# Sample-token products of three mixers issued in pairs into two column halves of the array

## Chip, cores and metric

One Trainium2 chip, all 8 cores, the same program on each with its own share of the batch: one prompt of 2048 tokens and 16 sample sequences of 4 tokens (64 sample tokens). The metric is the device time of the slowest core in microseconds, the median over several executions.

## What is computed

One inference step of a two-layer trunk: layer 0 mixes with multi-scale retention, layer 1 with sliding-window attention; each is followed by a SwiGLU FFN, with an RMS norm before each part and residual additions. The prompt and the sample tokens go through the same weights. Cut to the products that the change touches, for the sample tokens:

```python
# retention, per head h (4 heads, key 256, value 512)
v = (hs @ w_in)[..., v columns of h];  g = (hs @ w_in)[..., g columns of h]
q, k = rope(...), rope(...) / 16
o = retention(q, k, v, state[h])            # state: 16 batches x 256 x 512
ys += (silu(g) * rms_norm(o)) @ w_out[rows of h]
# attention
ys += sink_attention(...) @ w_swa_out       # 1024 x 1024
# SwiGLU, both layers, D_FF = 2816
ys += (silu(h @ w_gate) * (h @ w_up)) @ w_ffn_out
```

## The kernel before

Everything of the activations stays in SBUF: X (17 tiles of 1024 in f32: 16 of 128 prompt tokens, the last, NT, of NS = 64 sample tokens) and HT, the normed activations transposed, in bf16. Weights stream from HBM into a ring of 24576 elements per partition (plan_weights) by GpSimd's DMA queue; the DMA that overwrites a piece waits for the last matmul that read it.

The four parts run in this order: `retention`, `ffn(0)`, `swa`, `ffn(1)`.

**Retention** loops over 4 heads, and in each over 4 groups of 4 chunks of 128 prompt tokens. Behind the q, k and g projections of the first group stands `sample_pre`: q and k of the sample tokens (proj_fm, 64 moving columns), their rotation `rope` on VectorE (six instructions each), the products v and g (proj_tm: the 64 tokens are the weights, 512 columns of w_in move, eight matmuls each), the transposes of the rotated k, the scores, and the first matmul into a pinned bank `osi` that collects the sample output over the whole head. Each chunk adds two matmuls to it (64 weight columns, 512 moving), one per half of the batch's state, and updates that state. At the end of a head `gn_elem`, `gn_tr` and `gn_out` norm, gate and transpose the sample output and multiply it with w_ret_out: two output halves of 512 columns, four matmuls each, in two banks, and one addition to X.

**FFN** loops over six groups of 4, 4, 4, 4, 3 and 3 column tiles of 128. In each, five token tiles: four of 512 prompt tokens, then the 64 sample tokens. Per tile: gate and up for each u of the G column tiles (eight matmuls each), silu on ScalarE, a product on VectorE into ab[:, u], then the output product: for each half of 512 columns, G matmuls, one per u.

**Attention** (`swa`) runs 16 blocks of 128 prompt tokens; the sample tokens' projection is put in before block 8. After the blocks, `swa` does the sample attention over the caches. There the output bank `oacc` and the bank of the denominators `dacc` are already written in two halves of partitions, with matmuls of 64 weight columns in turn for hf = 0 and 1, and the scores of two kv heads go to the two halves of the rows (64 rows each) with two banks. Then comes the output product of the sample tokens: two halves of 512 columns, eight matmuls each.

**Order of the work.** No order is written by hand. Every operation is recorded by a helper with its reads and writes, so in the profile nearly all matmuls have the line of `mm` (L698), transposes that of `tr` (L702), VectorE's additions and products that of `tt` (L715), ScalarE's work that of `act` (L708). `Prog.schedule` then plans all five queues: it keeps a modelled time for each engine, and gives each engine, in turn, the ready operation of lowest program order among those it looks at. The modelled durations are those handed to `P.op` (dur), 0.000422 us per output column for a matmul:

```python
    def mm(self, out, lhsT, rhs, start, stop, reads, writes):
        return self.P.op("pe", lambda e: e.matmul(real(out), lhsT=lhsT, rhs=rhs, start=start, stop=stop), reads, writes,
                         dur=max(0.029, self._fsz(out) * 0.000422))
```

The PSUM banks are also given out by the planner. A pinned bank holds back all later ones while it has no place:

```python
                for vb in o.vbs:
                    if vb.phys is None:
                        if vb.vid > held or place.get(vb.vid, 0) > oldest[0] + AHEAD:
                            bad = True
                            break
```

`held` is the number of the first pinned bank that no operation has used yet; `osi` is such a bank, and its first operation is the last matmul of `sample_pre`.

Of the kernel before, what the change touches and what calls it, by code (L numbers as in the profile page):

```python
# [9 lines left out]
AF = mybir.ActivationFunctionType  # L10
# [23 lines left out]
TBL_PEN = 120  # L34
EPS_T = 0.05
RESERVE = 2
AHEAD = 12
DMA_RATE = 230e3

class Op:  # L40
    __slots__ = ("eng", "emit", "deps", "idx", "sig", "sigcnt", "slot", "cnt", "is_dma", "waits", "pre_slot_wait", "seq", "dur", "tbl", "reg", "vbs", "fin", "st",
                 "know", "prio", "nbytes")

    def __init__(self, eng, emit):
        self.eng = eng
        self.emit = emit
        self.deps = []
        self.idx = -1
        self.sig = False
        self.sigcnt = 0  # L50
        self.slot = None
        self.cnt = 0
        self.is_dma = False
        self.waits = []
        self.pre_slot_wait = 0
        self.seq = 0
        self.dur = 0.3
        self.tbl = None
        self.reg = 0
        self.vbs = ()  # L60
        self.fin = 0.0
        self.st = 0.0
        self.know = None
        self.prio = 0
        self.nbytes = 0
# [44 lines left out]
class Prog:  # L110
# [138 lines left out]
    def schedule(self):  # L249
# [30 lines left out]
        free_at = [0.0] * 8  # L280
        prev_ops = [[] for _ in range(8)]
        cur_tbl = [None]
        pipe = [0.0]
        total = len(allops)
        done = 0
# [74 lines left out]
        while done < total:  # L360
            for e in ENGS:
                if dirty[e]:
                    cache[e] = decide(e)
                    dirty[e] = False
            pick = None
            for e in ENGS:
                c = cache[e]
                if c is not None and (pick is None or c[2] < pick[0]):
                    pick = (c[2], e, c[1])
            if pick is None:  # L370
                left = {e: len(cand[e]) for e in ENGS}
# [12 lines left out]
            for vb in o.vbs:  # L384
                if vb.phys is None:
                    t, b = bank_slot(vb.n, place.get(vb.vid, -1) == oldest[0])
                    vb.phys = b
                    while oldest[0] < len(vbs) and vbs[oldest[0]].phys is not None:
                        oldest[0] += 1
                    for j in range(vb.n):  # L390
                        owner[b + j] = vb
                        for q in prev_ops[b + j]:
                            if q not in o.deps:
                                o.deps.append(q)
                    dirty["pe"] = True
            if e == "act" and o.tbl is not None:
                if cur_tbl[0] != o.tbl:
                    st += 1.3
                    cur_tbl[0] = o.tbl
            if o.is_dma:  # L400
                t_eng[e] = st + (0.95 if e == "pool" else 0.1)
                s0 = max(st + 1.6, pipe[0])
                pipe[0] = s0 + o.nbytes / DMA_RATE
                fin = pipe[0] + 0.5
            else:
                t_eng[e] = st + o.dur
                fin = t_eng[e] + LAT[e]
            o.fin = fin
            o.st = st
            order[e].append(o)  # L410
            done += 1
            if e == "pe":
                regs[o.reg] -= 1
            for vb in o.vbs:
                vb.left -= 1
                vb.fin = max(vb.fin, fin)
                vb.ops.append(o)
                if vb.left == 0:
                    for j in range(vb.n):
                        owner[vb.phys + j] = None  # L420
                        free_at[vb.phys + j] = vb.fin
                        prev_ops[vb.phys + j] = list(vb.ops)
                    dirty["pe"] = True
            for s_, issue_only in succ[id(o)]:
                k = id(s_)
                tt = st + 0.1 if issue_only else (fin if s_.eng != e or o.is_dma else t_eng[e] + SAME[e])
                if tt > ready[k]:
                    ready[k] = tt
                ndep[k] -= 1
                if ndep[k] == 0:  # L430
                    heapq.heappush(cand[s_.eng], (s_.prio, s_.seq, k))
                    dirty[s_.eng] = True
# [182 lines left out]
class Builder:  # L615
# [78 lines left out]
            n *= d_  # L694
        return n

    def mm(self, out, lhsT, rhs, start, stop, reads, writes):
        return self.P.op("pe", lambda e: e.matmul(real(out), lhsT=lhsT, rhs=rhs, start=start, stop=stop), reads, writes,  # L698
                         dur=max(0.029, self._fsz(out) * 0.000422))

    def tr(self, out, in_, ident, reads, writes):
        return self.P.op("pe", lambda e: e.transpose(out=real(out), in_=in_, identity=ident), reads, writes, dur=0.06)  # L702

    _TBL = {"Silu": "silu", "Sqrt": "sqrt", "Exp": "exp", "Ln": "exp"}

# [21 lines left out]

    def cp(self, out, in_, reads, writes, eng="dve"):
        return self.P.op(eng, lambda e: e.tensor_copy(out=out, in_=real(in_)), reads, writes, dur=self._vd(out, eng))

    def recip(self, out, in_, reads, writes):
        return self.P.op("dve", lambda e: e.reciprocal(out=out, in_=real(in_)), reads, writes, dur=self._vd(out, "dve"))  # L732
# [32 lines left out]
class Mega(Builder):  # L765
# [137 lines left out]
    def retention(self, next_norm):  # L903
# [75 lines left out]
            self.act(oTg[:, :, 0:n], pb[:, 0:4, 0:n], AF.Copy, tk, ["oTg"])  # L979

        def gn_out(h, n, xt):
            yi, yk = self.bank(2)
            wo = self.W[f"ro{h}"]
            for hf in range(2):
                for ec in range(4):
                    self.mm(self.psf((yi[0], yi[1] + hf))[0:n, :], oTg[:, ec, 0:n], wo[:, ec, hf * 512:(hf + 1) * 512], ec == 0, ec == 3,
                            ["oTg", self.wkey[f"ro{h}"]], [yk[hf]])
            xv = X[0:n, xt, :]
            self.tt(xv, xv, self.psf(yi, 2)[0:n, :], ALU.add, [("X", xt)] + yk, [("X", xt)])
            if h == RH - 1 and "nonext" not in self.dbg:  # L990
                if n == 128:
                    next_norm(xt, "a")
# [4 lines left out]
        for h in range(RH):  # L997
# [12 lines left out]
            def sample_pre():  # L1010
# [3 lines left out]
                bi, bk = proj_fm(f"rk{h}", NS, SEQ, st_keys)  # L1014
                rope(bi, bk, NS, SEQ, kr_s, "kr_s", 1.0 / 16.0)
                self.tt(qd_s, qr_s, qrow[:, 128:128 + NS].unsqueeze(1).broadcast_to([128, 2, NS]), ALU.mult, ["qr_s", "qrow"], ["qd_s"])
                bi, bk = proj_tm(f"rv{h}", NS, SEQ, st_keys)
                self.act(v_s[0:NS, :], self.psf(bi)[0:NS, :], AF.Copy, bk, ["v_s"])
                bi, bk = proj_tm(f"rg{h}", NS, SEQ, st_keys)
                self.act(sg_s[0:NS, :], self.psf(bi)[0:NS, :], AF.Silu, bk, ["sg_s"])  # L1020
                ti, tk = self.bank()
                pb = self.psb(ti).rearrange("p (a b) -> p a b", a=8)
                for hf in range(2):
# [114 lines left out]
    def ffn(self, l, last, next_norm=None):  # L1138
# [13 lines left out]
        for gi, G in enumerate(FFN_GROUPS):  # L1152
            wg, wu, wo = self.W[f"fg{l}_{gi}"], self.W[f"fu{l}_{gi}"], self.W[f"fo{l}_{gi}"]
            kg, ku, ko = self.wkey[f"fg{l}_{gi}"], self.wkey[f"fu{l}_{gi}"], self.wkey[f"fo{l}_{gi}"]
            for si, (tok0, n, htk) in enumerate(tiles):
# [16 lines left out]
                for tt_ in range((n + 127) // 128):  # L1172
                    m = min(128, n - tt_ * 128)
                    xt = (tok0 // 128 + tt_) if tok0 < SEQ else NT
                    yi, yk = self.bank(2)
                    for hf in range(2):
                        for u in range(G):
                            self.mm(self.psf((yi[0], yi[1] + hf))[0:m, :], ab[:, u, tt_ * 128:tt_ * 128 + m], wo[:, u, hf * 512:(hf + 1) * 512],
                                    u == 0, u == G - 1, [(abk, u), ko], [yk[hf]])
                    xv = X[0:m, xt, :]  # L1180
                    self.mark = self.tt(xv, xv, self.psf(yi, 2)[0:m, :], ALU.add, [("X", xt)] + yk, [("X", xt)])
                    if next_norm is not None and gi == ng - 1:
                        pend_norm.append(xt)
                    if last and gi == ng - 1:
# [31 lines left out]
    def swa(self, next_norm):  # L1216
# [274 lines left out]
        self.act(dsb, dsb, AF.Ln, ["dsb"], ["dsb"])  # L1491
        self.act(dsb, dsb, AF.Exp, ["dsb"], ["dsb"], scale=-1.0)
        self.tt(o_sn, oacc.rearrange("p (a t) -> p a t", a=8), dsb, ALU.mult, ok_ + ["dsb"], ["o_sn"])
        yi, yk = self.bank(2)
        for hf in range(2):
            for cc in range(8):
                self.mm(self.psf((yi[0], hf))[0:NS, :], o_sn[:, cc, :], wso[:, cc, hf * 512:(hf + 1) * 512], cc == 0, cc == 7, ["o_sn"] + kso, [yk[hf]])
        xv = X[0:NS, NT, :]
        self.tt(xv, xv, self.psf(yi, 2)[0:NS, :], ALU.add, [("X", NT)] + yk, [("X", NT)])
        next_norm(NT)  # L1500
        self.free("scos", "ssin", "gq", "esink", "esinkp", "ones", "vn", "qT_s", "kT_s", "pn", "kc0", "kc1", "vcc0", "vcc1",
                  "kTc0", "kTc1", "pc0", "pc1", "dsb", "o_sn")
# [119 lines left out]
```

How the kernel before makes its waits and increments, by code:

```python
        def run(e, eng):  # L516
            for o in self.ops[e]:
                for (k, v) in o.waits:
                    if k[0] == "eng":
                        eng.wait_ge(self.sems[k[1]], self.ops[k[1]][v].sigcnt)
                    else:
                        eng.wait_ge(self.slot_sems[k[1]], 16 * v)
                ins = o.emit(eng)
                if o.is_dma:
                    ins.then_inc(self.slot_sems[o.slot], 16)
                elif o.sig:
                    ins.then_inc(self.sems[e], 1)
            if e == "sp":
                for s, c in final_slots.items():
                    eng.wait_ge(self.slot_sems[s], 16 * c)
```

## Time and profile before

| | us |
|---|---|
| median of 3 runs (range) | 2051.95 (2050.99 to 2052.11) |
| the profiled execution, its own time | 2049.9 |
| span of its slowest core (5) | 2048.3 |
| spans of the 8 cores | 2038.8 to 2048.3 |
| granted clock, mean, of the 8 cores | 0.983 to 0.988 |

The profile shows TensorE twice: PE is the matmul, PEld the load of weights, which overlaps it. DVE is VectorE, ACT is ScalarE, POOL is GpSimd, SP is SyncE. A shape such as 128\*64 128x512 means 128 rows and 64 columns of weights, with 512 moving columns. Successive matmuls overlap in the records: one with 512 columns has a record of 0.379 us, and the next starts 0.216 us after it. The number behind a bar is the idle time ahead of the group, with what ended it.

### The profile page before, as it was taken

The page shows a single profiled execution, that of the slowest core. Times are in us where ns is not written, and L with a number is a line of the kernel's source. Part 1 is how long each engine was busy: PE and PEld are TensorE (multiplying, and loading weights), DVE is VectorE, ACT ScalarE, POOL GpSimd, SP SyncE. Part 2 cuts the span into 40 slices and gives each one's busy share as a digit, 9 for nine tenths or more (in the row PEclk, how much of TensorE's full clock was granted, in tenths as well). Part 3 has the DMA queues.
Part 4 walks back from the last instruction along what each step waited for, and adds up shares of the span by engine and source line. Part 5 has one row for each costly group of instructions (what it writes and reads, how often), then busy time and mean ns, then how long its engine had stood idle before and what let it go on. Part 6 is the DMA issues. An engine that isn't in the chain of part 4 may idle for free.

```text
span 2048.3 us, 29990 instructions; the slowest of 8 cores (2038.8 to 2048.3 us)
## 1 busy us (share of the span) xinstructions
PE 1933.2 (94%) x10858; PEld 883.7 (43%) x10858; DVE 1095.2 (53%) x1599; ACT 721.0 (35%) x1177; POOL 251.8 (12%) x463
## 2 busy tenths in 40 slices
PE   4989999999989999999999998898989999999998
PEld 2434444444434444444444444444444444444444
DVE  3677767766667864334334466655653333333444
ACT  2655444444436661111111155655654111111111
POOL 2211100101101120000000014223221000000000
PEclk9999999999999999999999999999999999999999
DMA  9935633833653271544023224000064040330213
GB/s 185 202 120 133 149 123 104 170 101 104 142 140 103 94 147 20 79 63 62 8 39 49 29 32 62 1 1 4 1 85 55 10 63 9 54 49 14 32 42 129
DMA packets 104255, 154.18 MB, mean 75 GB/s; under 512 B 6384, under 2 KB 57072, under 8 KB 104048
## 3 DMA queue, kind: packets, MB, share of 16 engines
q0 software_dynamic: 59920, 59.91, 21.6%
q1 hardware_dynamic: 44192, 92.36, 14.1%
q8 instruction: 90, 1.47, 0.3%
q14 instruction: 53, 0.43, 0.1%
HBM read 167.47 MB, written 48.76 MB: 106 GB/s over the span
## 4 chain that ended last, share of the span: by engine, by line
PE 86%; ACT 4%; DVE 3%; issue 3%; DMA 2%; POOL 1%; DVEq 0%; ACTq 0%; POOLq 0%; SPq 0%
PE PS L698 83%; ACT R L708 4%; PE PS L702 3%; DVE R L715 2%; DVE R L725 1%; DMA R<-w_ret_in 1%; DMA R<-w_ffn_in 1%; POOL R L715 1%; DMA R<-xp 0%; DMA R<-ck 0%; POOL R L719 0%; ACT L708 0%; POOL R L199 0%; DVEq L520 0%; DVE R L732 0%
## 5 line engine op out<-in xcount | busy, mean ns | idle before, releaser
L698 PE MATMUL PS<-R 128*128 128x512 bf16 (+6 forms) x9576 | 1870.8, 352 | 66.6 <-ACT R L708 28.2
L698 PEld LDWEIGHTS PS<-R 128*128 128x128 bf16 (+2 forms) x9576 | 804.4, 99 | 1047.0 <-issue 255.0
L715 DVE TENSOR_TENSOR R<-R,PS 128x1024 f32<-128x1024 f32 (+3 forms) x509 | 479.6, 949 | 661.5 <-PE PS L698 636.1
L708 ACT ACTIVATE R<-PS 128x512 bf16<-128x512 f32 (+7 forms) x666 | 406.5, 624 | 1147.4 <-PE PS L698 1020.9
L708 ACT ACTIVATE R<-R 128x1024 bf16<-128x1024 f32 (+4 forms) x298 | 287.2, 974 | 142.6 <-DVE R L715 41.5
L715 DVE TENSOR_TENSOR R<-PS,R 128x128 bf16<-128x128 f32 (+8 forms) x270 | 178.1, 681 | 124.7 <-PE PS L702 54.9
L725 DVE SCALAR_TENSOR_TENSOR R<-PS,R 128x512 f32<-128x512 f32 (+2 forms) x228 | 140.1, 638 | 60.5 <-PE PS L698 30.0
L715 POOL TENSOR_TENSOR R<-R 128x1 f32<-128x1 f32 (+5 forms) x238 | 153.1, 651 | 113.0 <-DVE R L715 91.1
L725 DVE SCALAR_TENSOR_TENSOR R<-R,PS 128x1024 f32<-128x1024 f32 x128 | 152.5, 1216 | 19.2 <-PE PS L698 15.7
L702 PE MATMUL PS<-R 128*128 128x128 bf16 (+1 forms) x1282 | 119.6, 225 | 42.5 <-ACT R L708 27.5
L702 PEld LDWEIGHTS PS<-R 128*128 128x128 bf16 (+1 forms) x1282 | 87.2, 100 | 111.1 <-issue 90.4
L715 DVE TENSOR_TENSOR R<-R 128x512 bf16<-128x512 f32 (+6 forms) x206 | 106.2, 543 | 26.1 <-PE PS L698 11.8
L719 POOL TENSOR_SCALAR R<-R 128x1 f32<-128x1 f32 (+1 forms) x136 | 30.5, 224 | 667.3 <-ACT R L708 666.0
L199 POOL DMA_DIRECT2D R<-w_ffn_in x24 | 21.7, 906 | 629.3 <-PE PS L698 603.3
L735 DVE MEMSET R<- 128x8 bf16 (+6 forms) x81 | 12.1, 151 | 47.8 <-PE PS L698 45.4
L708 ACT ACTIVATE R<-PS,R 128x256 bf16<-128x256 bf16 (+1 forms) x68 | 31.8, 469 | 13.9 <-PE PS L702 13.8
L738 DVE TENSOR_REDUCE R<-R 128x20 f32<-128x1280 bf16 (+1 forms) x17 | 25.1, 1475 | 0.0
L199 POOL DMA_DIRECT2D R<-w_ffn_out x12 | 9.2, 764 | 101.0 <-DMA R<-w_ffn_in 59.1
L199 POOL DMA_DIRECT2D R<-w_ret_in x16 | 14.8, 926 | 49.0 <-PE PS L698 32.6
L719 DVE TENSOR_SCALAR R<-R 64x256 bf16<-64x256 bf16 x64 | 17.3, 275 | 4.0 <-ACT R L708 3.0
L708 ACT ACT_TABLE_LOAD x9 | 11.5, 1283 | 16.1 <-DMA R<-xp 8.5
L708 ACT ACTIVATION_READ_ACCUMULATOR R<-PS 128x1 f32 (+1 forms) x68 | 13.3, 195 | 0.0
(18 smaller groups left out, 53.3 us busy)
## 6 DMA issues: line engine op xcount, KB each, us to landing
R<-state SPq DMA_DIRECT2D x64, 512.0 KB, 3.9
ss_out<-R SPq DMA_DIRECT2D x64, 512.0 KB, 2.9
R<-w_ffn_in POOLq DMA_DIRECT2D x16, 1024.0 KB, 13.3
R<-xp SPq DMA_DIRECT2D x16, 512.0 KB, 12.2
R<-w_ret_in POOLq DMA_DIRECT2D x8, 1024.0 KB, 9.8
R<-w_ffn_out POOLq DMA_DIRECT2D x8, 1024.0 KB, 12.1
yp<-R SPq DMA_DIRECT2D x16, 512.0 KB, 3.3
R<-w_ffn_in POOLq DMA_DIRECT2D x8, 768.0 KB, 10.8
```

Source lines behind the costliest of these rows:

```text
L199: return e.dma_start(out=out, in_=in_, **kw)
L698: return self.P.op("pe", lambda e: e.matmul(real(out), lhsT=lhsT, rhs=rhs, start=start, stop=stop), reads, writes, dur=max(0.029, self._fs ...
L702: return self.P.op("pe", lambda e: e.transpose(out=real(out), in_=in_, identity=ident), reads, writes, dur=0.06)
L708: return self.P.op("act", lambda e: e.activation(out=real(out), in_=real(in_), func=func, **kw), reads, writes, dur=(0.38 if "accum_out" i ...
L715: return self.P.op(eng, lambda e: e.tensor_tensor(out=out, in0=real(in0), in1=real(in1), op=op), reads, writes, dur=self._vd(out, eng))
L719: return self.P.op(eng, lambda e: e.tensor_scalar(out=out, in0=real(in0), scalar1=s1, scalar2=None, op0=op0), reads, writes, dur=self._vd( ...
L725: return self.P.op(eng, lambda e: e.scalar_tensor_tensor(out=out, in0=real(in0), scalar=scalar, in1=real(in1), op0=op0, op1=op1), reads, w ...
L735: return self.P.op(eng, lambda e: e.memset(ap, val), (), writes, dur=0.1 + self._fsz(ap) / 2000.0)
L738: return self.P.op("dve", lambda e: e.tensor_reduce(out=out, in_=in_, axis=AX.X, op=op), reads, writes, dur=0.12 + self._fsz(in_) / 900.0)
```

## The change

A new helper, `pair_out`, writes both 512-column halves of an output product into one bank: columns 0 to 511 of the result into partitions 0 to 63, columns 512 to 1023 into partitions 64 to 127, with the matmuls of both halves in turn. Two additions of 64x512 then take the place of one of 64x1024. It is used for the sample tokens' output product of each retention head, of each FFN group and of the attention. The v and g products of a head are issued in turn in the same way into one bank. The planner's costs are changed with it: `par=2` halves the modelled duration of a paired matmul, a transpose counts 0.057 and not 0.06, and each operation carries its form (row and column groups of its weights), whose change adds 0.095 us to the modelled start.

```diff
+FORM_SW = 0.095
...
+            if e == "pe":
+                if o.form and last_form[0] and o.form != last_form[0]:
+                    st += FORM_SW
+                last_form[0] = o.form
...
-    def mm(self, out, lhsT, rhs, start, stop, reads, writes):
-        return self.P.op("pe", lambda e: e.matmul(real(out), lhsT=lhsT, rhs=rhs, start=start, stop=stop), reads, writes,
-                         dur=max(0.029, self._fsz(out) * 0.000422))
+    def mm(self, out, lhsT, rhs, start, stop, reads, writes, par=1):
+        o = self.P.op("pe", lambda e: e.matmul(real(out), lhsT=lhsT, rhs=rhs, start=start, stop=stop), reads, writes,
+                      dur=max(0.029, self._fsz(out) * 0.000422) / par)
+        o.form = (lhsT.shape[0] + 31) // 32 * 1000 + (self._fsz(lhsT) + 31) // 32
+        return o
...
-        return self.P.op("pe", lambda e: e.transpose(out=real(out), in_=in_, identity=ident), reads, writes, dur=0.06)
+        o = self.P.op("pe", lambda e: e.transpose(out=real(out), in_=in_, identity=ident), reads, writes, dur=0.057)
+        o.form = (in_.shape[0] + 31) // 32 * 1000 + 4
+        return o
...
+    def pair_out(self, xt, wchunks, reads_of, lhs_of, nk):
+        bi, bk = self.bank(1)
+        for i in range(nk):
+            for hf in range(2):
+                self.mm(self.psf(bi)[hf * NS:(hf + 1) * NS, :], lhs_of(i), wchunks(i)[:, hf * 512:(hf + 1) * 512], i == 0, i == nk - 1,
+                        reads_of(i), bk, par=2)
+        o = None
+        for hf in range(2):
+            xv = self.X[0:NS, xt, hf * 512:(hf + 1) * 512]
+            o = self.tt(xv, xv, self.psf(bi)[hf * NS:(hf + 1) * NS, :], ALU.add, [("X", xt)] + bk, [("X", xt)])
+        return o
...
         def gn_out(h, n, xt):
+            if n == NS:
+                self.pair_out(xt, lambda i: wo[:, i, :], lambda i: ["oTg", self.wkey[f"ro{h}"]], lambda i: oTg[:, i, 0:n], 4)
+            else:
...
-                bi, bk = proj_tm(f"rv{h}", NS, SEQ, st_keys)
+                bi, bk = self.bank(1)
+                for dc in range(8):
+                    for q, wn in enumerate((f"rv{h}", f"rg{h}")):
+                        self.mm(self.psf(bi)[q * NS:(q + 1) * NS, :], HT[:, dc, SEQ:SEQ + NS], self.W[wn][:, dc, :], dc == 0, dc == 7,
+                                [self.wkey[wn]] + st_keys, bk, par=2)
                 self.act(v_s[0:NS, :], self.psf(bi)[0:NS, :], AF.Copy, bk, ["v_s"])
-                bi, bk = proj_tm(f"rg{h}", NS, SEQ, st_keys)
-                self.act(sg_s[0:NS, :], self.psf(bi)[0:NS, :], AF.Silu, bk, ["sg_s"])
+                self.act(sg_s[0:NS, :], self.psf(bi)[NS:2 * NS, :], AF.Silu, bk, ["sg_s"])
...
+                    if m == NS:
+                        self.mark = self.pair_out(xt, lambda u: wo[:, u, :], lambda u: [(abk, u), ko], lambda u: ab[:, u, 0:NS], G)
+                    else:
...
+        self.pair_out(NT, lambda i: wso[:, i, :], lambda i: ["o_sn"] + kso, lambda i: o_sn[:, i, :], 8)
         next_norm(NT)
```

## Rows read from the trace of the kernel before

**Rows 1.** The page: busy time by engine; shares of the last chain.

```profile
PE 1933.2 (94%) x10858; PEld 883.7 (43%) x10858; DVE 1095.2 (53%) x1599; ACT 721.0 (35%) x1177; POOL 251.8 (12%) x463
...
PE 86%; ACT 4%; DVE 3%; issue 3%; DMA 2%; POOL 1%; DVEq 0%; ACTq 0%; POOLq 0%; SPq 0%
```

**Rows 2.** Busy by stretch: its length, the engines, clock, DMA share, GB/s.

```profile
225.00:397.00 172.00, 166.06 (x851) 70.99 (x850) 119.93 (x211) 77.81 (x134) 18.38 (x39) 1.00 0.49 128
578.00:762.00 184.00, 171.25 (x945) 76.50 (x944) 132.80 (x222) 111.28 (x182) 30.28 (x72) 0.97 0.44 118
843.00:1190.00 347.00, 346.51 (x1824) 159.65 (x1824) 135.37 (x155) 45.80 (x86) 14.40 (x19) 1.00 0.38 53
1245.00:1550.00 305.00, 269.22 (x1930) 130.64 (x1931) 179.06 (x275) 174.43 (x259) 96.76 (x147) 0.94 0.19 27
1578.00:2049.00 471.00, 463.59 (x2447) 213.51 (x2444) 186.01 (x209) 55.38 (x107) 10.12 (x12) 1.00 0.25 46
```

**Rows 3.** Groups by shape on TensorE: 64 weight columns, 512 moving ones.

```profile
L698 PE MATMUL PS<-R 128*64 128x512 bf16 x352 | 92.8, 386 | 3.4 <-DVE R L715 2.1 <-ACT R L708 0.8
```

**Rows 4.** Groups by shape: one FFN output block, head 2's v and g.

```profile
L698 PE MATMUL PS<-R 128*64 128x512 bf16 x8 | 1.9, 382 | 0.0
...
L698 PE MATMUL PS<-R 128*64 128x512 bf16 x16 | 3.6, 380 | 0.0
```

**Rows 5.** Column-half pairs (timeline, then groups), then one row-half pair (timeline).

```profile
1548.83 0.23 PE L698 MATMUL PS<-R 128*64 128x128 bf16 x2
...
L698 PE MATMUL PS<-R 128*64 128x16 bf16 x16 | 0.4, 179 | 0.0
L698 PE MATMUL PS<-R 128*64 128x128 bf16 x2 | 0.2, 223 | 0.0
...
1529.41 0.39 PE L698 MATMUL PS<-R 64*128 64x512 bf16 x2
```

**Rows 6.** Timeline behind the first FFN's last sample block.

```profile
1245.57 4.37 PE L698 MATMUL PS<-R 128*64 128x512 bf16 x19 [1.90 <-DVE R L715]
...
1247.63 0.95 POOL L199 DMA_DIRECT2D R<-w_ffn_in  x1 [1.17 <-PE PS L698]
...
1249.29 1.15 ACT L708 ACTIVATE R<-R 128x1024 bf16<-128x1024 f32 x1 [3.55 <-POOL R L715]
```

**Rows 7.** VectorE's groups by shape: the sample additions, and half the width.

```profile
L715 DVE TENSOR_TENSOR R<-R,PS 64x1024 f32<-64x1024 f32 x17 | 20.6, 1212 | 20.1 <-PE PS L698 20.1
...
L715 DVE TENSOR_TENSOR R<-R 64x512 bf16<-64x512 f32 x2 | 1.3, 674 | 0.0
```

**Rows 8.** Head 4's start: first and last of the chain on VectorE, then timeline.

```profile
573.56 0.54 DVE R L725
...
588.51 0.24 DVE R L715
...
588.88 0.28 PE L702 MATMUL PS<-R 128*64 128x128 bf16 x2 [2.35 <-DVE R L715]
```

**Rows 9.** Timeline: last rotation and k transposes, head 2, then head 1.

```profile
240.80 0.23 DVE L715 TENSOR_TENSOR R<-R 128x64 bf16<-128x64 f32 x1
...
241.86 0.28 PE L702 MATMUL PS<-R 128*64 128x128 bf16 x2
...
55.12 0.23 DVE L715 TENSOR_TENSOR R<-R 128x64 bf16<-128x64 f32 x1
...
55.68 0.28 PE L702 MATMUL PS<-R 128*64 128x128 bf16 x2
```

**Rows 10.** Busy by stretch: the same sample work, head 2 and head 4.

```profile
241.86:245.09 3.23, 2.59 (x16) 1.14 (x15) 0.69 (x3) 1.43 (x3) 0.00 (x0) 1.00 0.36 50
588.88:594.19 5.31, 4.66 (x15) 1.64 (x15) 0.69 (x3) 0.94 (x2) 0.00 (x0) 0.51 0.06 10
```

**Rows 11.** TensorE's groups, 1190 to 1550 us, with the waits before them.

```profile
L698 PE MATMUL PS<-R 128*128 128x512 bf16 (+4 forms) x1725 | 294.1, 326 | 26.0 <-ACT R L708 16.3 <-DVE R L732 6.8 <-DVE R L715 2.2
L702 PE MATMUL PS<-R 128*128 128x128 bf16 (+1 forms) x565 | 51.8, 228 | 11.8 <-ACT R L708 6.8 <-DVE R L715 4.5
```

More of the change, by code:

```diff
@@ L40 @@
 class Op:
-    __slots__ = ("eng", "emit", "deps", "idx", "sig", "sigcnt", "slot", "cnt", "is_dma", "waits", "pre_slot_wait", "seq", "dur", "tbl", "reg", "vbs", "fin", "st",
+    __slots__ = ("eng", "emit", "deps", "idx", "sig", "sigcnt", "slot", "cnt", "is_dma", "waits", "pre_slot_wait", "seq", "dur", "tbl", "reg", "vbs", "fin", "st", "form",
                  "know", "prio", "nbytes")
@@ L62, in __init__ @@
         self.st = 0.0
+        self.form = 0
         self.know = None
@@ L282, in schedule @@
         cur_tbl = [None]
+        last_form = [0]
         pipe = [0.0]
@@ L981, in gn_out @@
         def gn_out(h, n, xt):
-            yi, yk = self.bank(2)
             wo = self.W[f"ro{h}"]
[L984 to L989, printed above, removed]
+            if n == NS:
+                self.pair_out(xt, lambda i: wo[:, i, :], lambda i: ["oTg", self.wkey[f"ro{h}"]], lambda i: oTg[:, i, 0:n], 4)
+            else:
+                yi, yk = self.bank(2)
+                for hf in range(2):
+                    for ec in range(4):
+                        self.mm(self.psf((yi[0], yi[1] + hf))[0:n, :], oTg[:, ec, 0:n], wo[:, ec, hf * 512:(hf + 1) * 512], ec == 0, ec == 3,
+                                ["oTg", self.wkey[f"ro{h}"]], [yk[hf]])
+                xv = X[0:n, xt, :]
+                self.tt(xv, xv, self.psf(yi, 2)[0:n, :], ALU.add, [("X", xt)] + yk, [("X", xt)])
             if h == RH - 1 and "nonext" not in self.dbg:
@@ L1174, in ffn @@
                     xt = (tok0 // 128 + tt_) if tok0 < SEQ else NT
[L1175 to L1179, printed above, removed]
-                    xv = X[0:m, xt, :]
-                    self.mark = self.tt(xv, xv, self.psf(yi, 2)[0:m, :], ALU.add, [("X", xt)] + yk, [("X", xt)])
+                    xv = X[0:m, xt, :]
+                    if m == NS:
+                        self.mark = self.pair_out(xt, lambda u: wo[:, u, :], lambda u: [(abk, u), ko], lambda u: ab[:, u, 0:NS], G)
+                    else:
+                        yi, yk = self.bank(2)
+                        for hf in range(2):
+                            for u in range(G):
+                                self.mm(self.psf((yi[0], yi[1] + hf))[0:m, :], ab[:, u, tt_ * 128:tt_ * 128 + m], wo[:, u, hf * 512:(hf + 1) * 512],
+                                        u == 0, u == G - 1, [(abk, u), ko], [yk[hf]])
+                        self.mark = self.tt(xv, xv, self.psf(yi, 2)[0:m, :], ALU.add, [("X", xt)] + yk, [("X", xt)])
                     if next_norm is not None and gi == ng - 1:
@@ L1493, in swa @@
         self.tt(o_sn, oacc.rearrange("p (a t) -> p a t", a=8), dsb, ALU.mult, ok_ + ["dsb"], ["o_sn"])
[L1494 to L1499, printed above, removed]
+        self.pair_out(NT, lambda i: wso[:, i, :], lambda i: ["o_sn"] + kso, lambda i: o_sn[:, i, :], 8)
         next_norm(NT)
```

## The prediction

> **What bounds the kernel now.** I read the page first: TensorE is busy for 94% of the span, and the chain that ended last lies on it for 86% [rows 1]. Then the busy time stretch by stretch, because these shares are averages over three different cases [rows 2]. In the FFN stretches TensorE hardly ever rests: 346.51 of 347 us in the first, 463.59 of 471 us in the second, which holds the end. A nanosecond saved there is a nanosecond off the end. A retention head is nearly so (166.06 of 172 us in the second head), but the last head has 171.25 of 184 us at a mean clock of 0.97. The attention stretch has 269.22 of 305 us at 0.94. Third, TensorE's matmuls by shape: 352 of them [rows 3] have 64 columns of weights and 512 moving columns. From the code, 128 of them are the per-batch state products of retention (4 heads x 16 x 2) and 24 the sample front of attention; neither is touched. The other 200 are what the diff pairs: 64 for v and g, 32 for the retention output, 88 in the two FFNs, 16 in the attention output. Last I read the timeline around each kind of block, since what stands behind a block decides whether its saving survives.
>
> **What a pair costs.** A block of the changed kind runs at one matmul per 0.216 us: eight take 1.9 us together with a mean record of 382 ns (0.379 + 7 x 0.216 = 1.89), and sixteen take 3.6 us [rows 4]. Does the array run two column halves at once? The attention sample part already issues such pairs. Two matmuls of 64 weight columns and 128 moving ones, one into each half of one bank, have records of 0.223 us by the group [rows 5], and both together fill 0.23 us, at full clock; one after the other, the second would add its 128 columns, 0.054 us (a quarter of the 0.216 that 512 take). Sixteen matmuls of 16 columns in such pairs, each with weights of its own, fill 0.4 us. With 512 columns only row halves show it: two fill 0.39 us, the length of a single record [rows 5]. So I take 0.216 us for a pair. Its two weight loads I take as hidden, since the sixteen small matmuls had sixteen of them within their 0.4 us. Bounds: nothing saved (0.432 us a pair) and all of it. 100 pairs x 0.216 = 21.6 us of TensorE time is the most that can come off. The two form switches at a block's edges are there before and after; I price them at nothing.
>
> TensorE: Matmul & The Clock Gate, part 3 of the Trainium skill, speaks for less: three column tiles of 32 gave 2.38 times, 0.79 of the ideal. By that page's ratio a pair would take 0.273 us, the sum below would be an estimated 11 us and not 15.0, and the time 2043; the short pairs of this trace show the full gain, and no row has 512 columns in column halves.
>
> **Where the saving survives, block by block.**
> FFN: twelve blocks. Eight of G = 4 give 4 x 0.216 = 0.86 us each, and full-array matmuls that wait for nothing follow: 6.9 us. Four have G = 3, 0.65 us each. Two of these, with full work behind them, pass: 1.3. The block at 1245.57 us stands after a wait of 1.90 us. GpSimd's weight DMA at 1247.63 waits for it, a scale for a norm stands behind that DMA on GpSimd, and ScalarE waits 3.55 us until 1249.29 for that scale [rows 6]. So a shorter block starts the whole queue sooner, 0.65. The last block ends the kernel, and behind it come VectorE's addition and the store of ys. The addition becomes two of 64x512; 64x1024 takes 1.212 us, the nearest row of half the width 0.674 [rows 7], so two with a gap of 0.1 take 1.45, 0.24 more. Net 0.41. FFN together 6.9 + 1.3 + 0.65 + 0.41 = 9.3 us. The other 16 additions cost 0.24 us each on VectorE, under TensorE's work (it is busy for 53% of the span [rows 1]), except the one below. Reading partitions 64 to 127 into 0 to 63 has no row; I take it as free, and at worst it costs these 17 places a few tenths each.
>
> Attention output: one block of 16 at 1569.74, FFN matmuls on both sides: 8 x 0.216 = 1.7 us.
>
> Retention output: four blocks of eight, 0.86 us each. Behind those of heads 1, 2 and 4 TensorE has full-array work at once: 2.6 us. Head 3's is lost: there the chain lies on VectorE from 573.56 us to 588.51 us without a rest [rows 8], and the block at 578.5 is beside it. Instead the longer addition of that block sits in the chain: -0.24. Sum 2.35 us.
>
> v and g: four blocks of sixteen, 1.73 us each on paper. This block is a cover. While TensorE does it, VectorE rotates the sample q and k, and the next TensorE work, the k transposes, needs the end of that. In head 2 the last rotation runs until 241.03 us and the transposes start at 241.86 [rows 9]. In head 4 the rotation ends at 588.74, the transposes start 0.14 us later at 588.88, and TensorE has waited 2.35 us [rows 8]. With that 0.14, head 2's transposes can start at 241.17, a gain of 0.69 and not 1.73; head 3 repeats this (410 to 414 us), and head 1 gives 55.68 - 55.49 = 0.19 [rows 9]. Head 4 gives nothing. Could the planner put other work into the gap? Not by the code: no later bank is given out while the pinned bank of the sample output is unplaced, and its first matmul stands behind this wait. So 0.69 + 0.69 + 0.19 = 1.6 us; bounds 0 and 6.9, and I stay near the lower.
>
> Sum: 9.3 + 1.7 + 2.35 + 1.6 = 15.0 us of the possible 21.6.
>
> **What takes some back.** In head 4 the wait of 2.35 us was followed by a fall of the clock to 1.2 GHz. The same sixteen matmuls from the transposes on (one record of them is missing in head 4) took 3.23 us at full clock in head 2 and 5.31 us at 0.51 in head 4 [rows 10]; a fall costs 2.1 us by that. The changed kernel waits 1.0 us in heads 2 and 3 (241.17 less 240.13, where the block shortened by 1.73 ends), 1.5 us in head 1 (55.49 less 53.95), and 1.7 us more in head 4. I count one further fall: -2.1. Then the planner's costs: a switch of form now counts 0.095 us, a transpose 0.057, a paired matmul half. That can reorder everything from retention to attention, on all queues, the DMA issues of SyncE and GpSimd with them; the first weighs most in the attention blocks, with row-half scores between full-array work, where TensorE waits 26.0 + 11.8 us now [rows 11]. No row gives a sign, so I price it at 0, bounds 5 us either way, an eighth of those waits. The output pair takes one bank for two, which can only free a place.
>
> Profiled execution: 2049.9 us (span 2048.3 and 1.6 around it). 2049.9 - 12.9 = 2037.0; the median of the runs, 2051.95, lies 2.05 us above that execution, so 2039.0.
>
> **Rivals.**
> *Half clock at every sample start.* All three other heads fall: 15.0 - 3 x 2.1 = 8.7, 2043. For it: the waits become 1 to 1.5 us, where there were none. Against it: head 4's fall had 2.35 us of waiting ahead of it. 0.15.
> *The pair streams one after the other at 512 columns.* Nothing saved, and the extra additions remain: 2052. Against it the rows with 128 columns [rows 5]. 0.04. Halfway between, where 512 columns overlap for half their length, 7.5 - 2.1 = 5.4 us are left, 2046.5; 0.06.
> *The new prices order the work better*, or fill the gap behind v and g after all: up to 21.6 us and some waits, 2029. 0.10.
> *The other side: the new prices order the attention stretch worse.* TensorE rests or waits 35.8 us of its 305 [rows 2]. The planner, which now sees TensorE as slower, places a score matmul right behind the exponential that it needs, and TensorE holds everything behind it. From a growth of the waits by 13 us, a third, the gain is gone; if they grow by a half, 18 us, it ends at 2039 + 18 = 2057. Against it: the new costs agree with the measured switches better than none. 0.04.
>
> **How the numbers follow.** The forecast as worked out has 0.61, with its own range of 2033 to 2044. The range that holds 8 in 10 takes in the half-clock case, the unknown of 5 us on both sides and most of the better order: 2030 to 2046. A difference under 0.2% (4.1 us) is what the measurement can't tell from none. Faster by more needs under 2047.9: the forecast, the half-clock case, the half overlap and the better order, 0.61 + 0.15 + 0.06 + 0.10, less 0.01 for upper ends, 0.91. Same: the serial pair and those ends, 0.05. Slower 0.04.
>
> **What the changed profile would show.** 200 records of 64 columns in pairs that start together; the FFN period of eight groups shorter by 0.86 us; after v and g a TensorE wait on VectorE of about 1 us in heads 2 and 3 and 4 in head 4; a last block of 0.8 us. I am wrong if pairs stand 0.216 us apart, if other work fills those waits (then more is gained), or if the waits of the attention stretch move by more than 5 us.

## The result, and the profile after

Median of 18 runs each: 2051.14 us before, 2047.07 us with the change; ratio 0.9983, interval 0.9975 to 0.999. The kernel became faster by 4.1 us, which is about the bound of 0.2% that a measurement can tell. I had forecast 2039.0 with a range from 2030 to 2046.

The experiments below were run in three batches, each beside the kernel before. In many runs of the second and third batch two cores of a die held a granted clock of 0.81 for some 150 us early on, and this widens the intervals and moves the ratios, so beside each ratio stands m, the median of the runs in which no core's mean clock was under 0.974. By it the kernel before is 2048.6, 2049.3 and 2048.7 us in the three batches.

The page of the changed kernel, to be held against [rows 1]: span, busy time by engine, shares of the last chain.

```profile
span 2042.9 us, 29984 instructions; the slowest of 8 cores (2033.1 to 2042.9 us)
...
PE 1918.9 (94%) x10858; PEld 872.5 (43%) x10858; DVE 1097.6 (54%) x1616; ACT 722.2 (35%) x1177; POOL 251.5 (12%) x463
...
PE 84%; DVE 5%; ACT 4%; issue 3%; DMA 2%; POOL 1%; DVEq 0%; ACTq 0%; POOLq 0%
```

TensorE is busy for 14.3 us less and the span of the slowest core is 5.4 us shorter. So the work came off, and a part of it came back as waiting: the chain has 5% on VectorE where it had 3%. The groups by shape on TensorE (the same columns as [rows 3, 4]): first all of the kernel, then one FFN block, then v and g of head 2.

```profile
L705 PE MATMUL PS<-R 128*64 128x512 bf16 x352 | 74.1, 390 | 4.6 <-ACT R L719 2.1 <-DVE R L726 2.1
...
L705 PE MATMUL PS<-R 128*64 128x512 bf16 x8 | 1.2, 388 | 0.0
...
L705 PE MATMUL PS<-R 128*64 128x512 bf16 x16 | 1.9, 382 | 0.0
```

The pairs run as forecast: 92.8 us became 74.1, eight matmuls fill 1.2 us where they filled 1.9, sixteen 1.9 where they filled 3.6.

Where did the time go? I cut both traces at the same instructions: the k transposes of the four heads, the first and last sample output block of each FFN, and the attention output block. TensorE in these stretches, before (slowest core 5), then after (slowest core 1); columns are the stretch, its length, PE busy (count), granted clock, DMA share, GB/s.

```profile
55.68:241.86 186.18, 172.46 (x946) 1.00 0.63 154
241.86:413.60 171.74, 165.80 (x850) 1.00 0.49 128
413.60:588.88 175.28, 165.98 (x850) 1.00 0.47 124
588.88:843.65 254.77, 244.28 (x1322) 0.98 0.32 84
843.65:1245.57 401.92, 398.90 (x2169) 1.00 0.33 46
1245.57:1569.74 324.17, 286.30 (x2093) 0.93 0.20 28
1569.74:1648.36 78.62, 78.54 (x424) 1.00 0.20 27
1648.36:2040.83 392.47, 391.85 (x2058) 1.00 0.26 48
```

```profile
54.63:250.67 196.04, 177.30 (x946) 0.96 0.60 144
250.67:419.36 168.69, 162.64 (x850) 1.00 0.49 129
419.36:592.62 173.26, 163.29 (x849) 1.00 0.49 129
592.62:852.59 259.97, 244.94 (x1322) 0.98 0.29 82
852.59:1250.83 398.24, 395.33 (x2169) 1.00 0.32 47
1250.83:1568.89 318.06, 281.57 (x2092) 0.95 0.20 29
1568.89:1646.21 77.32, 77.25 (x427) 1.00 0.17 28
1646.21:2035.56 389.35, 388.52 (x2058) 1.00 0.23 48
```

The first line, from head 1's k transposes to head 2's, is 9.86 us longer after, with the clock down from 1.00 to 0.96; the fourth, head 4 to the FFN's first sample block, is 5.20 longer. Every other stretch is shorter. One core is one sample, so here are the means over all eight cores of one execution each, as differences to before in us (the experiments' columns are explained below):

| stretch | before | after | f_all | f_novg | a_oldprices | b_prices | b_tr |
|---|---|---|---|---|---|---|---|
| to head 1's k transposes | 55.0 | -0.3 | -0.9 | -1.3 | -1.2 | -1.1 | -0.5 |
| head 1 | 187.1 | +5.8 | -0.7 | -0.7 | +2.9 | +5.8 | +3.4 |
| head 2 | 172.0 | -3.3 | -0.6 | -1.1 | -0.1 | -0.7 | +0.4 |
| head 3 | 175.3 | -2.0 | +0.3 | +0.1 | +2.0 | -0.7 | +1.4 |
| head 4 and on to the FFN's first block | 252.8 | +8.5 | +0.2 | -0.3 | +4.6 | +3.5 | +2.3 |
| first FFN, first to last block | 401.9 | -3.7 | -3.3 | -3.3 | -3.9 | -0.2 | -0.2 |
| attention | 321.5 | -6.1 | -0.9 | -4.0 | -3.1 | -5.9 | -4.8 |
| attention output to second FFN's first block | 78.6 | -1.3 | -1.5 | -1.5 | -1.7 | +0.7 | 0.0 |
| second FFN, first to last block | 392.5 | -3.1 | -3.7 | -3.7 | -3.7 | +0.6 | 0.0 |
| end | 7.5 | -0.1 | -0.2 | -0.2 | -0.1 | +0.1 | 0.0 |

Heads 1 and 4 lose 14.3 us between them, which is more than the missing gain. The attention stretch, 6.1 us shorter, does not wait less: in the mean of the eight cores TensorE is idle there for 37.0 us after and 37.8 before, but it is busy at half clock for 25.1 us where it was 38.1, and half of that difference is 6.5. The same stretch of f_novg, in the order of before, has 29.1 us of it and is 4.0 shorter, so the clock in attention moves by several us without any new order.

What happens in heads 1 and 4? All waits of TensorE on core 5, 42 to 235 us, before and then after (total, times, longest), without those under 0.7 us:

```profile
PE PS L698 <- DMA R<-w_ret_in: 7.6, 1, 7.6
PE PS L698 <- ACT R L708: 5.9, 8, 0.9
PE PS L702 <- DVE R L715: 2.8, 4, 1.5
PE PS L698 <- DVE R L725: 1.7, 3, 0.7
PE PS L698 <- DVE R L715: 1.6, 4, 0.6
PE PS L702 <- DVE R L725: 0.8, 1, 0.8
```

```profile
PE PS L705 <- DMA R<-w_ret_in: 8.8, 1, 8.8
PE PS L711 <- DVE R L736: 5.1, 5, 1.4
PE PS L705 <- ACT R L719: 4.4, 9, 0.8
PE PS L705 <- DVE R L726: 2.9, 5, 1.5
PE PS L711 <- ACT R L719: 2.2, 3, 1.5
PE PS L705 <- DVE R L736: 1.7, 3, 1.1
PE PS L711 <- DVE R L726: 1.5, 1, 1.5
```

Transposes (L711, before L702) wait on VectorE and ScalarE for 8.8 us where it was 4.2 (with the 0.6 of the row left out). The timeline of the changed kernel's core 5 shows three of these waits close together, and the clock by stretch what followed (last three numbers: clock, DMA share, GB/s):

```profile
116.92 0.38 PE L711 MATMUL PS<-R 128*128 128x128 bf16 x4 [1.42 <-DVE R L736]
...
120.86 0.37 PE L711 MATMUL PS<-R 128*128 128x128 bf16 x2 [1.48 <-DVE R L726]
122.36 5.81 PE L705 MATMUL PS<-R 128*128 128x512 bf16 x14 [1.13 <-DVE R L736]
```

```profile
117.00:127.00 10.00, 7.39 (x28) 2.80 (x28) 3.86 (x6) 6.67 (x10) 1.58 (x4) 0.51 0.15 54
```

TensorE did 28 matmuls in those 10 us at 1.2 GHz; the same core before did 45 there at a clock of 1.00, with one wait of 1.48 us. Summed over the stretches of head 1 and head 4 and averaged over the eight cores, TensorE was idle for 35.1 us after against 25.4 before, and the clock was at half for 22.0 us against 6.4, of which TensorE was busy for 18.9 and 6.2. That is 9.6 us more idle time (1.1 of it before head 2's k transposes, uncovered by the shorter v and g) and half of 12.7, 6.3 us, for work at half clock. From it come off the 3.5 us that the pairs of these two stretches should bring (two output blocks at 0.86 and head 2's v and g at 1.73). This makes some 12.5 of the table's 14.3 us; the rest is busy time that I can't assign.

### The profile page after: what moved, and what is told of

Same layout as the page of the kernel before. It is cut to its first block, busy times and chain, and to the rows that moved or that the text cites. A ratio compares the mean times of both kernels' runs of the same rounds, so it can differ in the third digit from the quotient of the medians.

```text
span 2042.9 us, 29984 instructions; the slowest of 8 cores (2033.1 to 2042.9 us)
## 1 busy us (share of the span) xinstructions
PE 1918.9 (94%) x10858; PEld 872.5 (43%) x10858; DVE 1097.6 (54%) x1616; ACT 722.2 (35%) x1177; POOL 251.5 (12%) x463
## 4 chain that ended last, share of the span: by engine, by line
PE 84%; DVE 5%; ACT 4%; issue 3%; DMA 2%; POOL 1%; DVEq 0%; ACTq 0%; POOLq 0%
PE PS L705 81%; ACT R L719 4%; DVE R L726 3%; PE PS L711 3%; DMA R<-w_ret_in 2%; DVE R L736 1%; POOL R L726 1%; DMA R<-w_ffn_in 1%; POOL R L730 0%; POOL R L201 0%; DVEq L527 0%; DVE R L755 0%; ACTq L527 0%; ACT L719 0%; DVE R L758 0%
## 5 line engine op out<-in xcount | busy, mean ns | idle before, releaser
L705 PEld LDWEIGHTS PS<-R 128*128 128x128 bf16 (+2 forms) x9576 | 795.5, 99 | 1050.1 <-issue 270.2
L719 ACT ACTIVATE R<-PS 128x512 bf16<-128x512 f32 (+8 forms) x666 | 406.3, 624 | 1140.5 <-PE PS L705 996.3
L736 DVE SCALAR_TENSOR_TENSOR R<-PS,R 128x512 f32<-128x512 f32 (+3 forms) x228 | 140.4, 638 | 55.6 <-PE PS L705 26.7
L711 PE MATMUL PS<-R 128*128 128x128 bf16 (+1 forms) x1282 | 118.0, 224 | 50.5 <-ACT R L719 29.5
L711 PEld LDWEIGHTS PS<-R 128*128 128x128 bf16 (+1 forms) x1282 | 85.5, 100 | 113.8 <-issue 98.4
L761 DVE TENSOR_REDUCE R<-R 128x20 f32<-128x1280 bf16 (+1 forms) x17 | 25.1, 1474 | 0.0
```

What stands on the lines that cost most here:

```text
L705: o = self.P.op("pe", lambda e: e.matmul(real(out), lhsT=lhsT, rhs=rhs, start=start, stop=stop), reads, writes, dur=max(0.029, self._fsz(o ...
L711: o = self.P.op("pe", lambda e: e.transpose(out=real(out), in_=in_, identity=ident), reads, writes, dur=0.057)
L719: return self.P.op("act", lambda e: e.activation(out=real(out), in_=real(in_), func=func, **kw), reads, writes, dur=(0.38 if "accum_out" i ...
L736: return self.P.op(eng, lambda e: e.scalar_tensor_tensor(out=out, in0=real(in0), scalar=scalar, in1=real(in1), op0=op0, op1=op1), reads, w ...
L761: return self.P.op("dve", lambda e: e.tensor_reduce(out=out, in_=in_, axis=AX.X, op=op), reads, writes, dur=0.12 + self._fsz(in_) / 900.0)
```

## The experiments

There are two families: those named f_ and g_ keep the plan of before and lay pairs into it; those named a_ and b_ change the planner's numbers.

### f_all: the order of before, all pairs laid in

The queues are planned by the old code with the old numbers; afterwards, in each contiguous run of marked matmuls on TensorE, the halves are put in turn. Two banks stay, the second half is written to partitions 64 to 127 of its own bank, and the two additions are one planned operation of the old price. So only the pairs are new, and not the order of anything else.

```diff
+            if e == "pe":
...
+                    lst[i:j] = sorted(lst[i:j], key=lambda o: o.pr[1:])
...
+                p0 = hf * NS if m == NS else 0
...
+                            o = self.mm(self.psf((yi[0], yi[1] + hf))[p0:p0 + m, :], ab[:, u, tt_ * 128:tt_ * 128 + m], wo[:, u, hf * 512:(hf + 1) * 512],
                                     u == 0, u == G - 1, [(abk, u), ko], [yk[hf]])
+                            if m == NS:
+                                o.pr = (self.nblk_id, u, hf)
```

> The order of every queue is that of the kernel before; inside each block of 200 sample matmuls the two halves are issued in turn, into the two partition halves of the two banks that they had, and the addition is two of 64x512. Theory A (the pairs pay as worked out, the changed kernel's new planned order gives it back): 12 to 15 us faster than before, ratio 0.993 to 0.994, with TensorE waiting about 1 us after v and g in heads 2 and 3. Rival B (the pairs themselves pay little in the kernel, because waits of retention absorb them): 3 to 6 us faster, ratio about 0.998, the same as the changed kernel.

Ratio 0.993 (0.9899 to 0.9961), m = 2038.0 against 2048.6: the pairs are worth 10.6 us. That lies between the two forecasts, nearer to A: the pairs pay, and somewhat less than worked out. Repeated in the third batch as f_all2:

> Order of before, all pairs, once more: 9 to 14 us faster than before.

0.9979 (0.9932 to 1.0025), m again 2038.0 (from 3 runs). The changed kernel in the same batch, as after2:

> The changed kernel once more, beside the next three on one chip. 2 to 6 us faster than before; of the four the slowest, 5 us or more behind the frozen order with all pairs if the order is the cause, within 2 us of it if the first comparison was chance.

0.9981 (0.9933 to 1.0029), m = 2046.0 against 2048.7 for the kernel before, a gain of 2.7 us where the 18 runs had 4.1. Two kernels with the same pairs and different orders thus lie 8.0 us apart in one batch, from 6 and 3 runs that don't overlap (2043.7 to 2048.5 and 2033.8 to 2039.1), and 6.5 us by the differences to before of the longer series (10.6 less 4.1). I count 6.5 to 8 us. The one bank of the changed kernel is not what costs it: its pairs fill 74.1 us and those of f_all, in two banks, 73.1. Heads 1 and 4 of f_all stand at -0.7 and +0.2 us in the table.

### f_novg: the same, v and g left as they were

```diff
-                self.nblk_id += 1
-                bi, bk = proj_tm(f"rv{h}", NS, SEQ, st_keys, 0)
+                bi, bk = proj_tm(f"rv{h}", NS, SEQ, st_keys)
```

> As the run before it, but v and g stay one after the other; only the output products (136 matmuls) are paired. Theory A: 11.5 to 13 us faster than before, because v and g give 1.6 us of their 6.9 at most and may lose that to the clock, so it ends within 2 us of the run with all pairs. Rival C (the v and g pairs cause falls of the clock that cost several us): at least 3 us faster than the run with all pairs. Rival B: 3 us faster than before.

0.9913 (0.9875 to 0.9951), m = 2036.0: with 64 fewer matmuls paired its median is 2 us under that of f_all, though the runs overlap (2034.2 to 2038.2 and 2035.1 to 2040.5). In the third batch:

> Order of before, only the output products paired, once more: 11 to 16 us faster than before. If v and g cost something through the clock it is 1 to 4 us under the run with all pairs; if they are neutral, the two are within 1 us.

0.9966 (0.9913 to 1.0019), m = 2036.4 against 2038.0 for f_all2: the same sign, from 3 overlapping runs each. So v and g bring nothing, and that they cost 2 us is likely but not shown.

### f_vg: only v and g paired

> Order of the kernel before; only v and g (64 matmuls) are paired, the output products stay as they were. Theory D (the shorter block only uncovers the rotations, and the clock falls there): between 0.5 us faster and 4 us slower than before, falls of the clock at 55 and 244 us on several cores and none of 6.9 us saved. Theory E (v and g pay the 1.6 us of the forecast): 1 to 2 us faster, with no more falls than before.

0.997 (0.9933 to 1.0007), m = 2049.9 against 2049.3: nothing gained by m, while the ratio's interval leaves room for a gain. The k transposes behind the shortened blocks, timelines of f_all (heads 1 to 4) and f_novg (heads 2 and 4), show why there was so little to gain:

```profile
54.20 0.27 PE L714 MATMUL PS<-R 128*64 128x128 bf16 x2 [1.35 <-DVE R L727]
...
240.69 0.27 PE L714 MATMUL PS<-R 128*64 128x128 bf16 x2 [0.98 <-DVE R L727]
...
412.63 0.27 PE L714 MATMUL PS<-R 128*64 128x128 bf16 x2 [0.98 <-DVE R L727]
...
588.14 0.39 PE L714 MATMUL PS<-R 128*64 128x128 bf16 x2 [4.54 <-DVE R L727]
```

```profile
242.32 0.27 PE L714 MATMUL PS<-R 128*64 128x128 bf16 x2
...
588.73 0.27 PE L714 MATMUL PS<-R 128*64 128x128 bf16 x2 [2.82 <-DVE R L727]
```

The waits are those I had worked out, 1.5, 1.0, 1.0 and some 4 us. The remaining 1.6 us are the size of one fall of the clock, and the clock did fall. The stretch 55 to 60 us, PE busy (count) and clock, on core 3 of f_all, then on core 1 of f_all, on which the clock did not fall:

```profile
55.00:60.00 5.00, 4.68 (x15) 0.66 1.05 307
```

```profile
55.00:60.00 5.00, 4.07 (x23) 1.00 1.03 331
```

In f_all six of eight cores fell there, four at head 2 and one at head 3; in f_vg it was five, five and three; before and in f_novg none fell at any of these three places (one profiled execution of each). Since the time is that of the slowest core, a fall on some cores can cost nearly as much as one on all.

### The planner's numbers: b_prices, b_tr, a_oldprices, p_all

b_prices is the kernel before with the two new prices (a form switch 0.095, a transpose 0.057) and no pair. b_tr is the kernel before with one number changed:

```diff
-        return self.P.op("pe", lambda e: e.transpose(out=real(out), in_=in_, identity=ident), reads, writes, dur=0.06)
+        return self.P.op("pe", lambda e: e.transpose(out=real(out), in_=in_, identity=ident), reads, writes, dur=0.057)
```

> The kernel before with nothing paired; the planner alone is changed: a change of form costs 0.095 us and a transpose 0.057. Theory A: the new order costs 6 to 10 us, in the first and the last retention head, less a gain of up to 5 in attention, so 2 to 8 us slower than before. Rival B: within 2 us of before, since the order makes no difference.

> The kernel before, the planner's transpose at 0.057 us and not 0.06; nothing else. Theory F (retention's order is so tight that any small change of a price reshuffles it and costs some us): head 1 or head 4 is 3 us or more longer than before, though no price that matters has changed. Theory G (it is the price of a form change that spoils retention): both heads within 1 us of before, the total within 1.5 us.

b_prices: 1.0001 (0.9974 to 1.0029), m = 2052.6, 4 us slower than before. b_tr: 1.0034 (0.9996 to 1.0072), m = 2056.3, 7 us slower, from 3 ns on the price of a transpose. The intervals alone would leave both open. The runs behind m do not: those of b_tr (7, 2052.7 to 2059.2) lie above all of the kernel before (16, 2046.8 to 2051.0), and of b_prices 10 of 11 lie above its highest but one. The column of b_tr in the table has the same shape as that of the changed kernel, longer in heads 1 and 4 and shorter in attention. Head 1 on the slowest core, b_prices and then b_tr, against the 186.18 us above:

```profile
54.44:251.22 196.78, 176.83 (x929) 0.97 0.61 148
```

```profile
54.39:244.73 190.34, 172.64 (x946) 1.00 0.62 147
```

a_oldprices is the changed kernel with its own recording (one bank, the halves in turn) and the old numbers:

```diff
-FORM_SW = 0.095
+FORM_SW = 0.0
...
-                      dur=max(0.029, self._fsz(out) * 0.000422) / par)
+                      dur=max(0.029, self._fsz(out) * 0.000422))
...
-        o = self.P.op("pe", lambda e: e.transpose(out=real(out), in_=in_, identity=ident), reads, writes, dur=0.057)
+        o = self.P.op("pe", lambda e: e.transpose(out=real(out), in_=in_, identity=ident), reads, writes, dur=0.06)
```

> The changed kernel's pairs and banks with the planner's costs of before (no price of form, transposes 0.06, a paired matmul at its full length). Theory A: the order is again near that of before, so 10 to 15 us faster than before. Rival B: 3 to 6 us faster, as the changed kernel. If it is slower than the run with the frozen order by more than 4 us, the one bank for two or the split addition reorders too, and the gain is a matter of which order comes out.

0.9972 (0.9944 to 1.0), m = 2046.3, a gain of 2.3 us: no more than the changed kernel's 2.7 to 4.1, and less than even rival B had. So the new prices aren't needed for the loss; the one bank, the new recording order and the added operation reorder the plan just as well. p_all is the plan of b_prices with all pairs laid into it afterwards:

> The order that the new prices give without pairs (that of the run with prices alone), frozen, and all pairs laid into it as in the frozen runs: the banks stay two and the modelled duration of a matmul whole. If pairs and order simply add, it is 9 to 14 us faster than before (prices alone were even with before), and the changed kernel's loss comes from what else moves its order, the one bank and the halved duration, and not from the price of a form. If it is only 2 to 6 us faster, as the changed kernel, the new prices' order is what the pairs do not pay in.

0.9982 (0.9931 to 1.0034), m = 2045.2 from 3 runs: 3.5 us under the kernel before, which is the second of the two outcomes, and 7.4 us below b_prices. Pairs pay in that order too, but less than the 10.6 us of the old one, and the sum is no better than the changed kernel (2046.0 in the same batch). So either half of the change, the prices or the recording, is enough to lose what is missing.

### Two attempts at a better version: g_novg, f_early

g_novg is f_novg with the new prices from attention on, since attention was 3 to 6 us shorter in the kernels with new orders. f_early records the q and k products and the rotation of the sample tokens ahead of the four prompt g products of a head, so that v and g cover less of the rotation; that makes a new plan.

```diff
+                if s == 0:
+                    sample_qk()
                 for cc in range(4):
```

> Output products paired and v and g left alone, retention and the first FFN in the order of before, and the new prices (form 0.095, transpose 0.057) only from the attention on. Theory A says the two effects of the new prices can be had apart: attention 2 to 6 us shorter than with the old order, retention as in the frozen order, so the total is 16 to 22 us under before and the fastest of all. Rival: the gain of attention in the run with prices alone was that of the falls of the clock or of a different start, and it is within 2 us of the run without the v and g pairs.

> All pairs, old prices, but the sample q and k products and their rotation are recorded ahead of the four prompt g products, which then cover the rotation. The planner orders anew. If the wait behind v and g is what takes their saving, TensorE's wait before the k transposes goes below 0.3 us in heads 2 and 3 and the falls of the clock there with it, and each head is 1 to 2.5 us shorter than with the frozen order; the whole is 3 to 6 us faster than that run unless another order in retention costs it again. If the wait is bound by something else (VectorE full), it stays above 0.7 us.

g_novg: 0.994 (0.9896 to 0.9985), m = 2039.1; f_early: 0.9953 (0.991 to 0.9995), m = 2040.2. Against the kernel before in their batch they gain 10.2 and 9.1 us, and f_novg gains 12.6 in its own, so neither beats it. In f_early the wait before the k transposes is down to 0.22 us in head 2 and gone in head 3, and the clock falls at neither. It stays in heads 1 and 4, as the first and third line show, on core 5:

```profile
54.68 0.27 PE L714 MATMUL PS<-R 128*64 128x128 bf16 x2 [1.14 <-DVE R L727]
...
240.81 0.27 PE L714 MATMUL PS<-R 128*64 128x128 bf16 x2 [0.22 <-DVE R L727]
...
588.22 0.27 PE L714 MATMUL PS<-R 128*64 128x128 bf16 x2 [3.44 <-DVE R L727]
```

By the cuts of the table, on the six cores that kept their clock, its heads 1 and 2 are 0.7 and 0.9 us shorter than those of f_all, and its heads 3 and 4 are 1.2 and 2.2 longer: the new order took back what the cover gave. In g_novg attention was 3.1 us shorter than before by the same count, no more than with the old order in f_novg (4.0): the rival was right that this gain was one of the clock.

## Why the prediction was wrong

**The pair: right.** 0.216 us for two, at 512 columns, with the second starting 3 to 4 ns after the first by the records. The rival of serial pairs and that of half overlap fell. The estimate of 0.273 us by the ratio on the page TensorE: Matmul & The Clock Gate, part 3, of the Trainium skill, isn't borne out for two halves of 64 columns: sixteen such matmuls fill 1.9 us, which is 8 x 0.216 and a matmul's end, and by 0.273 they would fill 2.35.

**FFN, 9.3 us: the right mechanism, a term sized too high.** A block of G = 4 saves 0.76 and not 0.86 us: by the starts of the records it takes 1.091 us from its first matmul to the next full-array one, and took 1.846. The fourth pair starts 293 ns after the third: it waits for VectorE's product ab[3], which ends 0.15 us before it, and which the longer block hid. Leaving the block then takes 336 ns, 24 more than where no pair waits. My "full-array matmuls that wait for nothing" looked behind the block and not into it. In f_all the stretches from the first to the last block give 3.3 and 3.7 us where the terms have 4.1 each (4 x 0.86 + 0.65). The first gives less because in its first block the fourth pair comes 642 ns after the third. The end gives 0.2 for 0.41; there the third pair waits, and the block fills 1.12 us where I had 0.8. The block at 1245 us, priced at 0.65, has such steps too: on cores at full clock the ScalarE instruction of [rows 6] starts 3.72 us after the block's first matmul before, 3.32 in f_all and 3.49 in the changed kernel, so it brings 0.40 and 0.23. FFN together: 7.6 us in f_all.

**Attention output 1.7 and retention output 2.35: right.** The first is 1.72 us by the starts of the records and 1.5 by its stretch in f_all and f_novg; the second, the four heads of f_novg summed, 2.0.

**v and g 1.6 us, and one more fall of the clock: the waits right, the worth 0.** The cover argument held to 0.15 us in heads 1 to 3. Of the falls I counted one; they came at up to three sample starts, on part of the cores each. My own sum without v, g and the fall is 15.0 - 1.6 = 13.4 us, and f_novg measures 12.6. This is closer than the terms deserve: by the stretches they measure 7.6 + 1.5 + 2.0 = 11.1 us, and the other 1.5 come from no term of mine (attention had less time at half clock in that kernel's profile).

**The step that failed: "No row gives a sign, so I price it at 0, bounds 5 us either way."** With the order kept, my sum of 12.9 us stands against a measured 10.6. The new order took 6.5 to 8 us of that back, which is more than the 5 us that I had as the bound. I also looked in the wrong place: the rival with a worse order had it in attention, where "TensorE rests or waits 35.8 us of its 305", and attention was 6.1 us shorter, with its idle time the same to 0.8 us. It was heads 1 and 4 of retention, where transposes of the prompt's chunks wait for VectorE and ScalarE. Two things pointed there beforehand and I used neither: the last head already waited and lost clock, 171.25 busy of 184 us at 0.97 [rows 2]; and a fall of the clock, at the 2.1 us of [rows 10], can make a wait of 1 to 1.5 us cost more than twice its length. The bound of 5 us was an eighth of the waits of the stretch in which nothing went wrong.

**What is shown and what is open.** Shown: pairs in the old order bring 10.6 us, and new orders without pairs cost 4 (new prices) and 7 us (one price by 3 ns). The changed kernel's shortfall lies in heads 1 and 4 and is, for the most part, idle time and half clock. All four plans that were made anew without moving the sample work (after, a_oldprices, b_prices, b_tr) are worse there than the one before. Open: which instruction's new place starts the first wait, and why a new order is worse in these heads each time. The halved duration of a paired matmul was not tried by itself; a_oldprices, without it, loses as much. That v and g cost 2 us when paired is likely and not shown.

## What to carry to other kernels

Where a planner orders the queues, measure a change of instructions in the old order first, by laying it into the finished plan; otherwise a reorder of several us hides it, and a change of 3 ns in one modelled duration can be such a reorder. A block that covers another engine's chain gives little or nothing when it is shortened, and where the clock falls after the uncovered wait it may cost: here the lowest median (2036.0 us, 12.6 under the kernel before) is that of the version that pairs only the output products. Compare the clock of a stretch before crediting a shorter one to fewer waits. Look into the block as well as behind it: its own last operand may be what the longer block hid.

## What the runs showed of the hardware

Two column halves of 64, with 128 rows and 512 moving columns, overlap in full, whether the halves go to one bank (the changed kernel) or to two (f_all: the group of 352 is busy for 73.1 us). The matmuls of a pair start 3 to 4 ns apart. Leaving a block for the full array took 311 to 312 ns from the last start, of pairs (retention and attention output in f_all and the changed kernel) as of single ones (before), where a plain step is 216; it took 336 only in the FFN blocks whose last pair had waited. The Trainium skill says in TensorEngine Tiling (Array Packing), Key Properties, that a change of tiling mode drains TensorE, and gives no number. The 95 ns that the exits take beyond a plain step fit that. VectorE's addition of partitions 64 to 127 into 0 to 63 had no row before; both halves together show about the cost that I had taken from a row without it:

```profile
L726 DVE TENSOR_TENSOR R<-R,PS 64x512 f32<-64x512 f32 x34 | 23.3, 684 | 18.8 <-PE PS L705 17.1
```

684 ns in the mean over both kinds, against 674 for the half width without PSUM [rows 7]. Taken apart, the 17 first additions (partitions 0 to 63) take 679 ns and the 17 second ones 690: the shift of partitions costs at most 12 ns. And the granted clock fell to 1.2 GHz after waits of 0.98 to 1.5 us (f_all, f_vg and the changed kernel) with other short waits around them, on some cores of an execution and not on others with the same instructions: the wait alone doesn't settle it.
